# Rounding and subtracting a weight unit in one operation of 4096 elements instead of two of 2048

## The edit

ScalarE rounds the whole unit in one operation and VectorE subtracts the whole unit in one. Each signals both pieces when it ends; ScalarE waits until both pieces of the buffer it writes are free, and VectorE until both are rounded. TensorE's code is as before, with its waits by piece.

```diff
             def high_part(u, S, landed, buffer, used=None):
 
                 act.wait_ge(weights_in[u], landed * 16)
-                for p in range(2):
-                    act.wait_ge(high_used, S * 2 + (p + 1) if used is None else used)
-                    s.activation(half_unit(high_of[buffer], p), half_unit(ring[ring_of[u]], p), ACT.Copy
-                                 ).then_inc(high_set, 1)
+                act.wait_ge(high_used, S * 2 + 2 if used is None else used)
+                s.activation(high_of[buffer][:], ring[ring_of[u]][:], ACT.Copy).then_inc(high_set, 2)
...
-            def low_part(u, S, buffer, pieces=(0, 1)):
-
-                for p in pieces:
-                    dve.wait_ge(high_set, S * 2 + (p + 1))
-                    at = ring_of[u]
-                    v.tensor_tensor(half_unit(ring_low[at], p), half_unit(ring[at], p), half_unit(high_of[buffer], p),
-                                    ALU.subtract).then_inc(low_set, 1)
+            def low_part(u, S, buffer):
+
+                dve.wait_ge(high_set, S * 2 + 2)
+                at = ring_of[u]
+                v.tensor_tensor(ring_low[at][:], ring[at][:], high_of[buffer][:], ALU.subtract).then_inc(low_set, 2)
```

## The program it belongs to

```python
D_MODEL, SEQ, N_EXPERTS, TOP_K = 1024, 512, 32, 4

def reference(x, ...):
    ...                                    # norm, attention and pooling, out projection
    f = rms_norm(h, norm_ffn_g[l]).reshape(B * L, D_MODEL)
    y = moe_ffn(f, w_router[l], b_router[l], w_gate[l], b_gate[l], w_up[l], b_up[l], w_down[l], b_down[l])
    h = h + y.reshape(B, L, D_MODEL)
    return rms_norm(h, norm_final_g)[:, N_META:]

def moe_ffn(h, ...):
    ...                                    # top 4 of 32 logits, softmax over the four
    def expert_block(args):                # toks: the rows of expert e
        toks, e = args
        xb = h_pad[toks]
        gate = jnp.minimum(xb @ w_gate[e] + b_gate[e], SWIGLU_LIMIT)
        up = jnp.clip(xb @ w_up[e] + b_up[e], -SWIGLU_LIMIT, SWIGLU_LIMIT)
        glu = gate * jax.nn.sigmoid(SWIGLU_ALPHA * gate)
        return ((up + 1.0) * glu) @ w_down[e] + b_down[e]
    ...                                    # times the gate, summed per token
```

## Baseline

| what | value |
|---|---|
| time, median of 3 runs | 1409.86 us (1409.38 to 1411.79) |
| the profiled execution | 1407.71 us |
| its span | 1406.0 us |
| TensorE (PE) busy | 1352.6 us, 96% |
| VectorE (DVE) busy | 1158.1 us, 82% |
| ScalarE (ACT) busy | 897.6 us, 64% |
| mean granted TensorE clock | 0.976 of full speed |

### Its profile

How to read it: one execution, slowest core, us unless ns; L and a number is a source line. 1 busy time by engine, 2 the same in 40 slices (tenths; PEclk the granted TensorE clock), 3 DMA queues, 4 the chain that set the end, 5 groups by cost and what they waited for, 6 DMA issues and landing times.

```text
span 1406.0 us, 18829 instructions
## 1 busy us (share of the span) xinstructions
PE 1352.6 (96%) x6513; PEld 884.9 (63%) x6513; DVE 1158.1 (82%) x1112; ACT 897.6 (64%) x816; POOL 260.6 (19%) x164
## 2 busy tenths in 40 slices
PE   6999995999999999999999999999999999999995
PEld 5887454666666666666666666666666666666663
DVE  5766127788888888888888888888888888888885
ACT  4133104577777777777777777777777777777774
POOL 2910001111111111111111111111111111111110
PEclk8899995999999999999999999999999999999998
DMA  8002904999999999999999999999999999999974
GB/s 268 1 1 80 371 32 167 336 374 373 374 373 374 370 374 362 384 369 378 374 371 372 370 375 379 369 372 372 372 373 374 380 375 370 377 370 375 377 291 141
DMA packets 121609, 453.03 MB, mean 322 GB/s; under 512 B 6809, under 2 KB 9666, under 8 KB 121586
## 3 DMA queue, kind: packets, MB, share of 16 engines
q1 hardware_dynamic: 111634, 424.91, 79.9%
q0 software_dynamic: 6464, 21.96, 6.5%
q10 hardware_dynamic: 3488, 5.85, 1.3%
HBM read 435.00 MB, written 17.70 MB: 322 GB/s over the span
## 4 chain that ended last, share of the span: by engine, by line
PE 94%; DMA 3%; DVE 1%; ACT 1%; issue 1%; SPq 0%; ACTq 0%; POOL 0%; POOLq 0%; DVEq 0%
PE bank L1207 52%; PE bank L1213 25%; PE bank L1133 4%; PE bank L1007 3%; PE bank L1034 3%; PE bank L1027 3%; PE bank L1193 2%; DMA ring<-in_w_in 1%; DMA wout<-in_w_out 1%; PE bank L1073 1%; PE bank L1081 0%; PE bank L1072 0%; PE bank L1082 0%; DMA sums<-y_both,to_row 0%; ACT high_of L602 0%
## 5 line engine op out<-in xcount | busy, mean ns | idle before, releaser
L824 DVE TENSOR_TENSOR ring_low<-ring,high_of 128x2048 fp32r<-128x2048 f32 x388 | 868.0, 2285 | 95.7 <-ACT high_of L602 95.7
L602 ACT ACTIVATE high_of<-ring 128x2048 fp32r<-128x2048 f32 x388 | 713.4, 1913 | 0.0
L1207 PE MATMUL bank<-high_of,x_split 128*80 128x512 f32 x2080 | 529.4, 396 | 0.0
L1207 PEld LDWEIGHTS bank<-high_of,x_split 128*80 128x80 f32 x2080 | 298.6, 148 | 165.9 <-issue 10.4
L1213 PE MATMUL bank<-ring_low,x_split 128*80 128x512 f32 x1040 | 283.3, 394 | 0.0
L494 POOL TENSOR_TENSOR pace<-steps 1x1 f32<-1x1 f32 x67 | 74.6, 1114 | 1077.3 <-ACT y_both L670 560.8
L1207 PE MATMUL bank<-high_of,act_split 128*80 128x512 f32 x1024 | 258.1, 394 | 0.0
L1213 PEld LDWEIGHTS bank<-ring_low,x_split 128*80 128x80 f32 x1040 | 153.7, 148 | 86.5 <-issue 0.2
L1207 PEld LDWEIGHTS bank<-high_of,act_split 128*80 128x80 f32 x1024 | 149.0, 148 | 79.5
L670 ACT ACTIVATE y_both<-bank,gate_c 80x512 f32<-80x512 f32 x64 | 40.3, 680 | 198.9 <-PE bank L1213 198.9
L1213 PE MATMUL bank<-ring_low,act_split 128*80 128x512 f32 x512 | 139.2, 394 | 0.0
(11 more groups left out here) (184 smaller groups left out, 781.0 us busy)
## 6 DMA issues: line engine op xcount, KB each, us to landing
ring<-in_w_gate SPq DMA_DIRECT2D x66, 2048.0 KB, 10.0
ring<-in_w_up SPq DMA_DIRECT2D x64, 2048.0 KB, 10.2
ring<-in_w_down SPq DMA_DIRECT2D x64, 2048.0 KB, 9.8
ring<-in_w_in SPq DMA_DIRECT2D x2, 2048.0 KB, 16.7
wout<-in_w_out SPq DMA_DIRECT2D x2, 2048.0 KB, 13.8
bias_use<-bias_rows SPq DMA_DIRECT2D x194, 3.0 KB
hx<-in_x SPq DMA_DIRECT2D x4, 512.0 KB, 4.2
sums<-hx ACTq DMA_DIRECT2D x1, 2048.0 KB, 8.3
```

What stands on the lines that cost most here:

```text
L602: s.activation(half_unit(high_of[buffer], p), half_unit(ring[ring_of[u]], p), ACT.Copy).then_inc(high_set, 1)
L824: v.tensor_tensor(half_unit(ring_low[at], p), half_unit(ring[at], p), half_unit(high_of[buffer], p), ALU.subtract).then_inc(low_set, 1)
L1207: mm(bank[first_bank + h][0:CAP, :], x[:, k0 + k, :], wh[:, k, h * COLS:(h + 1) * COLS], start=False, stop=False)
```

## Forecast, written ahead of the run

The prediction took TensorE to bound the expert loop. It summed 1409.9 + 57 (UP_0) + 28 (DOWN_0) = 1495 us, and took 1492 us for VectorE's other work shifting earlier, range 1472 to 1504.

## Measured

The kernel now needs 6.3% more time.

| | before | after |
|---|---|---|
| median | 1409.79 us (1409.38 to 1411.79, 4 runs) | 1498.22 us (1497.65 to 1499.10, 4 runs) |
| span of the profiled execution | 1406.0 us | 1497.3 us |
| TensorE busy | 1352.6 us, 96% | 1382.9 us, 92% |
| VectorE busy | 1158.1 us | 1146.9 us |
| ScalarE busy | 897.6 us | 880.9 us |

The changed kernel takes 1.063 times as long (95% interval 1.0617 to 1.0644), 88.4 us more. Both engines that the change touches have less work, and the kernel is slower.

What follows compares the result with a forecast made beforehand.

Steps and rivals of the forecast that it cites:

- TensorE bounds the loop, and the change saves only work that is off its path: Expert loop: TensorE, busy 96% of the span, keeps its work; ScalarE and VectorE save a little, from 3.7 and 4.5 us.
- UP_0 stalls, because its rounding starts only after the previous expert's output is scaled: At UP_0, TensorE waits for the low part: 1.4 us in 24 experts, 2.85 us in 8 with table load, 57 us.
- DOWN_0 stalls by 0.9 us: At DOWN_0, the subtraction would end at 842.07, TensorE wants the first piece at 841.18: 28 us over 32 experts.
- The stalls add up: Stalls at UP_0 and DOWN_0 sum, as TensorE goes on in order and both starts follow its progress: 57 + 28 us.
- The other units keep slack: Units other than UP_0 and DOWN_0 are prepared early enough to hide some 3.9 us of latency; UP_1 within 0.1 us.
- the deduction of 3 us: Whole kernel: the sum of 1495 us was taken as 1492, for stalls that shift VectorE's other work a little earlier.

## Afterwards

### Why the prediction was right in direction and size, and what it missed

The prediction was 1492 us, in a range of 1472 to 1504, and the changed kernel takes 1498.22 us against 1409.79. The main cause of the loss is that TensorE, the engine that bounds the expert loop, now waits for low weights which a subtraction of a whole unit delivers too late: 87 waits of its weight loads, 100.1 us in all, where the kernel before has none. With the rounding back in halves and only the subtraction whole the kernel took 1503.98 us. With both operations in halves for three of the six units, the UP_0, UP_1 and DOWN_0 units, it took 1413.36 us.

- **TensorE bounds the loop, and the change saves only work that is off its path.** Right. VectorE's busy time fell from 1158.1 to 1146.9 us and ScalarE's from 897.6 to 880.9, and the kernel became slower. The single operations measured 4419 and 3629 ns, where 4.42 and 3.67 us had been estimated from the pairs of halves, 4.5 and 3.7 us.
- **UP_0 stalls, because its rounding starts only after the previous expert's output is scaled.** Right in mechanism. The forecast was 24 stalls of 1.4 us (its own figures give 1.3) and 8 of 2.85 us, where a table load comes ahead of the rounding: 57 us. Counted from the high weights of the same piece, the low weights come 1.41 and 2.82 us later than before, so the lateness was forecast well. But the prediction took the lateness of one weight load for the loss, and the loads that follow a stall run closer together: four take 0.76 us where they took 0.92. Over the whole piece the loss is 1.25 and 2.67 us. And there are seven long stalls, not eight, since UP_0 does not wait in the very first expert. That makes 24 x 1.25 + 7 x 2.67 = 49 us.
- **DOWN_0 stalls by 0.9 us.** The low weights come 0.89 us late, and the net loss is 0.72 us for the same reason, so 23 us and not 28. With rounding and subtraction of DOWN_0 alone in halves an expert took 36.97 us instead of 37.67, and the kernel 1471.65 us.
- **The stalls add up.** Right for these two units: with DOWN_0 back in halves the wait at UP_0 stayed at 1.49 us. It is not a rule for all parts of the change. With rounding whole and the subtraction in halves the kernel took 1440.26 us, some 31 us more than before, through another wait: VectorE's row of work up to the activation starts later, and the transposes on TensorE wait for it, 34.5 us in all. In the changed kernel no weight load waits for the activation, since TensorE already stands still at UP_0 while VectorE works. Halving the rounding again, with the subtraction left whole, gave nothing back, since the subtraction still needs both halves.
- **The other units keep slack.** DOWN_1 does so only behind the stall at DOWN_0: with that stall gone, TensorE waited 0.24 us for DOWN_1's low weights in each expert.
- **Missed: TensorE's clock.** No term stood for it. After the long stall in the first expert of a body, 2.93 us between weight loads, the granted clock of a stretch of 4 us was 0.57 on average, against 1.00 before and after it, and the rest of that unit took 4.33 us instead of 2.76. That happened in all seven bodies behind the first: 7 x 1.57 = 11 us. A stretch wholly inside such a slow one, in the kernel with DOWN_0 in halves, had a granted clock of 0.50, which is the lower of the two levels, 1.2 GHz for 2.4. The Trainium skill ("TensorE: Matmul & The Clock Gate", Part 1: The HAM clock gate) describes two rates of this clock, half and full, which follow how busy the engine has lately been. The trace agrees: weights were loaded every 0.42 to 0.43 us in the slow stretch, which came after an idle time.
- **Missed: UP_1.** It was said to come within 0.1 us and to cost nothing. It waits up to 0.47 us and loses 0.20 us net in 23 experts. In the very first one it waits 1.70 us and loses 1.47. Together that is 6 us.
- **Missed: the deduction of 3 us** from the sum, for stalls that let VectorE's other work come earlier. No such gain shows.

The measured terms are 49 + 23 + 11 + 6 = 89 us, against 88.4 us between the medians. The two profiled executions differ by 91.3 us in their spans; in the changed kernel's the expert loop began 2.3 us later, a start that varied by 5 us over all traces. The predicted terms were 57 + 28 - 3 = 82 us. Two terms were too large by 13 us together and 17 us were not there at all, so part of the closeness is errors that cancel, and that is luck.

### What to carry to other kernels

When a producer's work is merged into one operation, price the latency up to its first consumer and not only the fixed cost saved; here halving two operations cost 0.07 us of VectorE's and 0.08 us of ScalarE's busy time per unit and bought 3.9 us of earlier start. Look at each unit for where its producer's start is tied to the bound engine's own progress, and at the unit right behind it: there later delivery became a stall, in nearly every expert. Halves belong in those places; whole operations in the other three units cost 4.5 us of 1409 here. And price a stall by what the whole piece loses, not by how late its first load comes.

### What the runs showed of the hardware

- A pair of halves costs nearly nothing over one whole operation. A half subtraction takes 2285 ns and the whole 4419, but two halves in a row took 4.48 to 4.50 us, not 4.57, since the second starts before the first has ended in the records. On ScalarE it is 1913 ns, 3629 ns and 3.71 us.
- The same idle time may or may not cost TensorE its clock. In the kernel with DOWN_0 alone in halves, stalls of 2.92 us kept the full clock in three bodies and lost it in four (granted clock 1.00 and 0.50 behind one of each), which cost 1.4 to 1.6 us each time. With the rounding in halves and the subtraction whole, six of seven such experts lost it (40.5 to 40.7 us) and one kept it (39.1 us). What decides between the two is not shown. The shorter stalls of the changed kernel, 1.49 to 1.86 us at UP_0, were all followed by full clock (2.59 us of TensorE's work in the 2.6 us from 832.40 at a granted clock of 1.00). The Trainium skill (same page and section) calls the number of slow matmuls at a kernel's start run-variable; what varied here was whether the slow stretch came at all.
- Moving one function's table load brought in another: with the gate function's load placed behind the rounding of UP_0, the compiled program loaded a table ahead of the rounding too, 1.28 us each, and the time stayed at 1497.89 us.
